# Expert weights loaded as whole matrices of 2 MB into pairs of ring stages, with the gate's halves ahead of the up matrix's

**Profile.** One profiled execution on the slowest core, in us unless ns is written; L12 is line 12 of the kernel. 1 busy time (PEld: TensorE's weight loads), 2 busy tenths in 40 slices (PEclk: granted clock), 3 DMA queues, 4 the chain that ended last, 5 costly groups with the idle time before them and its releaser, 6 DMA issues.

```text
span 1162.5 us, 15417 instructions
## 1 busy us (share of the span) xinstructions
PE 1094.4 (94%) x5621; PEld 858.4 (74%) x5621; DVE 851.3 (73%) x1208; ACT 680.4 (59%) x1003; POOL 355.5 (31%) x433
## 2 busy tenths in 40 slices
PE   5999999999879999889789999999999999999995
PEld 4999999889658777768567777777777777666663
DVE  6645354454676776667868998988988988888893
ACT  6424232222465655543567787787877877777783
POOL 2323333233421111121204424434344343222220
PEclk9999999999999999999899999999999999999999
DMA  8012030302301122323699999999999999999972
GB/s 244 2 54 55 19 92 1 91 19 91 128 6 45 66 92 91 127 92 121 252 392 375 370 377 373 372 375 374 369 376 379 361 370 362 367 356 367 373 308 46
DMA packets 77403, 253.64 MB, mean 218 GB/s; under 512 B 18832, under 2 KB 43408, under 8 KB 52752
## 3 DMA queue, kind: packets, MB, share of 16 engines
q1 hardware_dynamic: 70160, 235.85, 54.4%
q0 software_dynamic: 7168, 16.79, 6.2%
HBM read 240.03 MB, written 20.97 MB: 225 GB/s over the span
## 4 chain that ended last, share of the span: by engine, by line
PE 40%; DMA 10%; DVE 3%; ACT 1%; issue 1%; POOL 1%; POOLq 0%; SPq 0%; ACTq 0%; DVEq 0%
DMA raw<-in_w_gate 9%; PE banks L2115 8%; PE banks L2117 8%; PE banks L2116 8%; PE banks L2132 4%; PE banks L2134 4%; PE banks L2136 4%; PE banks L2091 1%; DVE wlo L2036 1%; PE banks L2100 1%; ACT whi L1985 1%; DMA xn_rows<-hn 0%; DMA out<-y_sb,table_i 0%; PE banks L1656 0%; PE banks L1658 0%
## 5 line engine op out<-in xcount | busy, mean ns | idle before, releaser
L2036 DVE TENSOR_TENSOR wlo<-raw,whi 128x2048 fp32r<-128x2048 f32 x190 | 427.9, 2287 | 52.2 <-ACT whi L1985 52.1
L1985 ACT CAST whi<-raw 128x2048 fp32r<-128x2048 f32 x188 | 354.0, 1910 | 39.9 <-DMA raw<-in_w_gate 24.1
L2115 PE MATMUL banks<-whi,rT_hi 128*96 128x512 f32 x512 | 206.6, 403 | 7.2 <-DVE wlo L2036 6.3
L1967 POOL DMA_INDIRECT out<-y_sb,table_i x32 | 149.2, 4663 | 202.4 <-ACT y_sb L2003 197.2
L2117 PE MATMUL banks<-whi,rT_lo 128*96 128x512 f32 x512 | 202.6, 396 | 0.0
L2116 PE MATMUL banks<-wlo,rT_hi 128*96 128x512 f32 x512 | 201.5, 394 | 0.0
L2115 PEld LDWEIGHTS banks<-whi,rT_hi 128*96 128x96 f32 x512 | 82.8, 162 | 42.9 <-DVE wlo L2036 7.3
L2117 PEld LDWEIGHTS banks<-whi,rT_lo 128*96 128x96 f32 x512 | 82.8, 162 | 36.3 <-issue 0.5
L2116 PEld LDWEIGHTS banks<-wlo,rT_hi 128*96 128x96 f32 x512 | 83.3, 163 | 31.2 <-issue 0.3
L1958 POOL DMA_INDIRECT rows<-xn_rows,table_i x30 | 50.0, 1666 | 182.3 <-PE banks L2091 182.3
L871 ACT ACTIVATE qk_sq<-banks 128x256 f32<-128x256 f32 x32 | 12.3, 385 | 129.8 <-PE banks L1514 129.8
(11 more groups left out here) (250 smaller groups left out, 2037.3 us busy)
## 6 DMA issues: line engine op xcount, KB each, us to landing
raw<-in_w_gate SPq DMA_DIRECT2D x64, 1024.0 KB, 23.8
raw<-in_w_up SPq DMA_DIRECT2D x64, 1024.0 KB, 24.1
raw<-in_w_down SPq DMA_DIRECT2D x64, 1024.0 KB, 27.4
c_raw<-in_w_in SPq DMA_DIRECT2D x12, 512.0 KB, 3.7
q_raw<-in_w_in SPq DMA_DIRECT2D x12, 512.0 KB, 6.2
x_stage<-in_x SPq DMA_DIRECT2D x8, 512.0 KB, 6.6
wo_raw<-in_w_out SPq DMA_DIRECT2D x2, 2048.0 KB, 7.7
h_sb<-in_x SPq DMA_DIRECT2D x8, 512.0 KB, 5.2
```

Of the source, the lines that this page charges most:

```text
L1967: pool.indirect_dma_start(out=s.out_rows, out_offset=bass.IndirectOffsetOnAxis(ap=s.table_i[:, e:e + 1], axis=0), in_=s.y_sb[e % 2][:], in ...
L1985: act.copy(s.w_hi[i % HI][:], s.raw[i % RING][:]).then_inc(s.hi_ready, 1)
L2036: dve.tensor_tensor(s.w_lo[i % RING][:], s.raw[i % RING][:], s.w_hi[i % HI][:].bitcast(F32), ALU.subtract).then_inc(s.lo_ready, 1)
L2115: pe.matmul(o, s.rT_hi[e % 2][:, c, :], hi[:, c4, :], start=(c == 0), stop=False)
```

**Old kernel.**

- time, median of 3 runs: 1164.49 us (1161.64 to 1164.96)
- time of the profiled execution: 1164.27 us
- span of the core in its profile: 1162.5 us
- TensorE busy: 1094.4 us, 94%
- VectorE busy: 851.3 us, 73%
- ScalarE busy: 680.4 us, 59%
- GpSimd busy: 355.5 us, 31%
- moved by DMA: 253.64 MB, mean 218 GB/s

**Task.**

```python
def expert_block(args):                       # rows of the tokens that chose expert e
    xb, e = args
    return (jax.nn.silu(xb @ w_gate[e]) * (xb @ w_up[e])) @ w_down[e]
# w_gate, w_up: (32, 1024, 512); w_down: (32, 512, 1024); float32, 2 MB a matrix
y_assign = out_rows[dest] * sw[:, None].astype(out_rows.dtype)
y = jax.ops.segment_sum(y_assign, st, num_segments=n_tok)
x = x + y
```

**Modification.** A pair of tiles (one whole matrix) gets one transfer of 2 MB into two adjoining stages. The ring has 14 stages, which are 7 pairs, and a pair is loaded again when the second of its tiles is used. The first 14 tiles are still loaded as halves: 0 to 5 in the attention's last units, 6 to 9 near its end, 10 to 13 after the gathers. The order within an expert is gate half 0, gate half 1, up half 0, up half 1, and the waits and the PSUM bank of each tile follow it. A pair signals one semaphore, that of its first stage (`landing`).

```diff
-EARLY = ((), (0,), (1,), (2,), (3, 4), (5,), (6,), ())
+EARLY = ((), (0,), (1,), (2,), (3, 4), (5,), (), ())
-RING = 15
+RING = 14
-        raw = [at(f"raw{r}", 8 + 8 * ((r + 8) % RING), [P, 2048]) for r in range(RING)]
+        pair_at = [8 + 16 * ((k + 4) % (RING // 2)) for k in range(RING // 2)]
+        raw2 = [at(f"raw_pair{k}", pair_at[k], [P, 2, 2048]) for k in range(RING // 2)]
+        raw = [raw2[r // 2][:, r % 2, :] for r in range(RING)]
...
             if q < 4:
-                rows_of = (w_gate, w_up)[q % 2][0, bass.ds(e, 1)].rearrange("a (p c) n -> p (a c) n", c=KC)
-                eng.dma_start(buffer[:].rearrange("p (c n) -> p c n", c=4),
-                              rows_of[:, 4 * (q // 2):4 * (q // 2) + 4, :]).then_inc(done, 16)
+                rows_of = (w_gate, w_up)[q // 2][0, bass.ds(e, 1)].rearrange("a (p c) n -> p (a c) n", c=KC)
+                eng.dma_start(buffer.rearrange("p (c n) -> p c n", c=4),
+                              rows_of[:, 4 * (q % 2):4 * (q % 2) + 4, :]).then_inc(done, 16)
...
+        def load_pair(eng, i):
+
+            e, q = ORDER[i]
+            w, c = ((w_gate, KC), (w_up, KC), (w_down, FC))[q // 2]
+            eng.dma_start(raw2[i % RING // 2][:].rearrange("p a (c n) -> p (a c) n", c=c // 2),
+                          w[0, bass.ds(e, 1)].rearrange("a (p c) n -> p (a c) n", c=c)).then_inc(loaded[i % RING], 16)
+
+        def landing(i):
+
+            return loaded[i % RING if i < RING else i % RING // 2 * 2]
...
-    CONV_KEYS = (7, 11)
+    CONV_KEYS = (6, 10)
...
     def sync(sp):
-        for i in range(RING, len(ORDER)):
-            sp.wait_ge(s.used, i - RING + 1)
-            s.load_tile(sp, i)
+        for i in range(RING, len(ORDER), 2):
+            sp.wait_ge(s.used, i + 1 - RING + 1)
+            s.load_pair(sp, i)
...
             if i >= HI:
-                act.wait_ge(s.loaded[i % RING], s.landed(i))
+                act.wait_ge(s.landing(i), s.landed(i))
                 act.wait_ge(s.used, i - HI + 1)
-                act.copy(s.w_hi[i % HI][:], s.raw[i % RING][:]).then_inc(s.hi_ready, 1)
+                act.copy(s.w_hi[i % HI][:], s.raw[i % RING]).then_inc(s.hi_ready, 1)
...
         def activate(e):
-            act.wait_ge(s.used, PLACE[e, 2] + 1)
+            act.wait_ge(s.used, PLACE[e, 1] + 1)
...
-            if q == 2:
+            if q == 1:
                 pe.wait_ge(rT_lo_ready, 2 * e + 2)
...
-            o = ps[0:SLOTS, gate_banks(e) + q % 2, :]
+            o = ps[0:SLOTS, gate_banks(e) + q // 2, :]
             for c4 in range(4):
-                c = 4 * (q // 2) + c4
+                c = 4 * (q % 2) + c4
```

More of the change, by code:

```diff
@@ L236, in layer_kernel @@
         h_rstd = at("h_rstd", 206.875, [P, 2])
-        raw = [at(f"raw{r}", 8 + 8 * ((r + 8) % RING), [P, 2048]) for r in range(RING)]
-        w_lo = [at(f"wlo{r}", 8 + 8 * ((r + 8) % RING), [P, 2048], F32R) for r in range(RING)]
+        pair_at = [8 + 16 * ((k + 4) % (RING // 2)) for k in range(RING // 2)]
+        raw2 = [at(f"raw_pair{k}", pair_at[k], [P, 2, 2048]) for k in range(RING // 2)]
+        raw = [raw2[r // 2][:, r % 2, :] for r in range(RING)]
+        w_lo = [at(f"wlo{r}", pair_at[r // 2] + 8 * (r % 2), [P, 2048], F32R) for r in range(RING)]
         w_hi = [at(f"whi{k}", 128 + 8 * k, [P, 2048], F32R) for k in range(HI)]
@@ L294, in load_part @@
             if q < 4:
-                rows_of = (w_gate, w_up)[q % 2][0, bass.ds(e, 1)].rearrange("a (p c) n -> p (a c) n", c=KC)
-                eng.dma_start(buffer[:].rearrange("p (c n) -> p c n", c=4),
-                              rows_of[:, 4 * (q // 2):4 * (q // 2) + 4, :]).then_inc(done, 16)
+                rows_of = (w_gate, w_up)[q // 2][0, bass.ds(e, 1)].rearrange("a (p c) n -> p (a c) n", c=KC)
+                eng.dma_start(buffer.rearrange("p (c n) -> p c n", c=4),
+                              rows_of[:, 4 * (q % 2):4 * (q % 2) + 4, :]).then_inc(done, 16)
             else:
                 rows_of = w_down[0, bass.ds(e, 1)].rearrange("a (p c) n -> p (a c) n", c=FC)
-                eng.dma_start(buffer[:].rearrange("p (c n) -> p c n", c=2),
+                eng.dma_start(buffer.rearrange("p (c n) -> p c n", c=2),
                               rows_of[:, 2 * (q - 4):2 * (q - 4) + 2, :]).then_inc(done, 16)
@@ L334, in layer_kernel @@
         s.load_tile, s.load_part = load_tile, load_part
-        s.landed, s.used = landed, used
+        s.landed, s.landing, s.load_pair, s.used = landed, landing, load_pair, used
         s.at, s.in_slot, s.entry, s.places_a, s.chosen_a = at, in_slot, entry, places_a, chosen_a
@@ L983, in split_hi @@
             def split_hi(i):
-                act.wait_ge(s.loaded[i], s.landed(i))
-                act.copy(s.w_hi[i][:], s.raw[i][:]).then_inc(s.hi_ready, 1)
+                act.wait_ge(s.landing(i), s.landed(i))
+                act.copy(s.w_hi[i][:], s.raw[i]).then_inc(s.hi_ready, 1)
             square_x(0)
@@ L1334, in split_lo @@
                 dve.wait_ge(s.hi_ready, i + 1)
-                dve.tensor_tensor(s.w_lo[i % RING][:], s.raw[i % RING][:], s.w_hi[i % HI][:].bitcast(F32),
+                dve.tensor_tensor(s.w_lo[i % RING][:], s.raw[i % RING], s.w_hi[i % HI][:].bitcast(F32),
                                   ALU.subtract).then_inc(s.lo_ready, 1)
@@ L2286, in body @@
             for c in range(KC):
-                pe.wait_ge(spare_loaded[c // 4], i * 32 + 32)
                 for g in range(2):
-                    w = s.raw[2 * (c // 4) + g][:].rearrange("p (c n) -> p c n", c=4)
+                    pe.wait_ge(spare_loaded[g], i * 32 + 32)
+                    w = s.raw[2 * g + c // 4].rearrange("p (c n) -> p c n", c=4)
                     ins = pe.matmul(ps[0:SLOTS, g, :], s.spare_xT[:, c, :], w[:, c % 4, :], start=(c == 0), stop=(c == KC - 1))
@@ L2298, in body @@
                 pe.wait_ge(spare_loaded[2], i * 32 + 32)
-                w = s.raw[4 + c // 2][:].rearrange("p (c n) -> p c n", c=2)
+                w = s.raw[4 + c // 2].rearrange("p (c n) -> p c n", c=2)
                 for n in range(2):
```

**Forecast.** In the expert stage TensorE and full DMA run close together, and late in it the loads lag. Sum: 1164.5 + 2.9 (cushion) + 1.1 (pairs) = 1168.5 us, range 1161 to 1178; chances 0.14 faster, 0.40 within 0.3%, 0.46 slower.

**Outcome.** New time over old: 1.0061, so slower.

| | before | changed |
|---|---|---|
| time, median | 1163.95 us (4 runs) | 1171.14 us (4 runs, 1169.0 to 1173.48) |
| ratio, 95% interval | | 1.0061 [1.0045, 1.0078] |
| profiled execution | 1164.27 us | 1169.0 us |
| span in its profile | 1162.5 us | 1167.2 us |

The account below looks back on a forecast made before the run.

Parts of the forecast that it names:

- Balance of TensorE and DMA: Expert stage: TensorE, at 17.66 us per expert, is busy for all of 700 to 800 while DMA is full at 374 GB/s.
- Fewer transfers save nothing: Weight loads: same bytes in half as many transfers; a deep queue already hides the fixed cost, so nothing comes off the path.
- Order and waits cost nothing: Within an expert: the order of gate and up adds no wait; activation and second half of token rows stay where they stood.
- Lost cushion: One tile fewer is loaded ahead of the expert stage, which puts the end of the loads back by 2.9 us.
- The pair as a unit: Pairs requested only when their second tile is used, usable only when both halves landed: 1.1 us at the thin-queue start.
- The faster transfer: Runs of 16 KB lift the transfer rate 1% or more over 560 us (5.6 us), also returning 2.4 us: 1162 us.
- Scatters held up: On the long side, longer runs could hold up the scatters sharing the queues; range left open to 1178 us.

**Why the prediction was right, and which of its steps were not.**

Forecast were 1168.5 us and "slower" as the likeliest, and 1171.1 us came (ratio 1.0061 [1.0045, 1.0078]). The direction and the range held. The two terms of the sum, 2.9 us for a tile fewer loaded ahead and 1.1 us for pairs asked for late and usable only whole, were sized the wrong way round. That their sum of 4.0 us came near the 7.2 us measured is partly luck: the one error took back some of the other, and the range was 17 us wide.

**Main cause.** Most of the 7.2 us is the price of the 2 MB pairs: with single loads, and all else as in the changed kernel, the time was 1.0009 [0.9993, 1.0025] of that before. A matrix that arrives as one transfer is used only when all of its 2 MB are in, so ScalarE's rounding of the first half begins about one half later than with a transfer for each half. Each of its 16 KB packets holds one partition's part of both halves, so the first half itself is not complete before the last packets. (A tile is one half, 1 MB; an expert has six, and TensorE takes 2.94 us for one.) While the loads were well ahead this was free. Late in the stage, where the lead is used up, it stalls TensorE some 30 us earlier than before: in the profiled execution at tile 132, by 2.2 us of idling and then 3.41 us at half clock, which cost 1.7 us more. With 0.5 us over the ten tiles ahead of it that makes 4.5 us of the 4.7 us by which that profile's span is longer.

The experiment that shows it keeps two 1 MB transfers, requested together: landing apart they cost 1.0018 [1.0003, 1.0032]; with ScalarE held until both had landed, 1.0029 [1.0015, 1.0043] in one timing and 1.0063 [1.0039, 1.0086] in another, with TensorE stalled at tile 132 in both traces (2.08 and 0.74 us). These timings were made apart, on different chips, and the first two intervals overlap, so the traces carry more of the weight. By that wait alone TensorE's time from tile 8 to tile 186 rose from 531.1 to 533.8 and 532.7 us; the changed kernel took 533.7 to 534.5 us, the kernel before 529.0. Over tiles 140 to 180 TensorE began a tile with a mean of 6.7 tiles' worth of weights landed beyond those it had used where halves landed apart, and with 7.7 and 7.5 where both were waited for; the changed kernel had 7.5 to 7.7. So the bytes were there, and 0.8 to 1.0 of a tile of lead, some 2.4 to 2.9 us of TensorE's time, could not be used.

The Trainium skill, "DMA: Bandwidth & Descriptors", section "Why a DMA increments its semaphore by 16 and not by 1", says that an intermediate value of a transfer's semaphore does not tell which bytes have landed; the trace agrees so far as ScalarE began on tile 132 only after the whole 2 MB transfer, at 967.26 us.

**Balance of TensorE and DMA: right.** The forecast rested on TensorE at 17.66 us an expert beside a full DMA. In the changed kernel TensorE took 17.65 us, and DMA moved 375 GB/s from 700 to 800, against 374.

**Fewer transfers save nothing: right.** Half as many requests moved neither the rate nor the pace in the middle of the stage (the same figures).

**Order and waits cost nothing: right, within the spread.** Single loads with a ring of 14 and one tile fewer ahead gave 1.0006 [0.9990, 1.0021], and with the new order as well 1.0009 [0.9993, 1.0025].

**Lost cushion, forecast 2.9 us: too large.** One tile fewer ahead, alone, cost 1.0014 [1.0001, 1.0028], 1.6 us of 1164.9; the kernels that combined it with the shallower ring and the order came out at 0.7 and 1.0 us. The first interval alone holds 2.9 us, but the mean of the three kernels' 36 runs is 1.0 us above that of the kernel before. The step that failed took the end to be tied byte for byte to the loads. In the trace with only the tile fewer, the loads caught up half of it by tile 18 (11.8 tiles' worth ahead, against 12.3 before); with the shallower ring they did not (11.4), so why the missing tile costs less than its own 2.9 us stays open.

**The pair as a unit, forecast 1.1 us at the thin start: too small, and half of it misplaced.** The figure had no row behind it. The late request does cost bytes at the start: from 595 to 605 us DMA moved 331 GB/s against 418 before, and at tile 18 the changed kernel's loads were 10.4 to 10.8 tiles' worth ahead, against 11.5 with single loads. But TensorE loses nothing there: both kernels' tiles run 0.07 us apart from tile 8 to tile 120. What must land whole is paid for about 370 us later, where the lead over TensorE is gone. Pairs cost, beyond the other parts of the change, 5.6 to 8.4 us by ratios of different timings (1.0061, 1.0081 and 1.0057 for the changed kernel, against 1.0009 for the same kernel with single loads), and 3.5 to 4.3 us by the traces' tiles 8 to 186 (533.7 to 534.5 against 530.2). The late request is about 1 us of that: halves asked for together and landing apart gave 1.0018 where single loads, timed beside them, gave 1.0009.

**The faster transfer, named as the strongest way to a better time: worth little, and mostly not of the long runs.** By the DMA records between 640 and 950 us a packet of 16 KB took 0.671 us and one of 8 KB 0.338 us, 0.8% less per byte, and the changed kernel moved 106.8 MB of weights between them where the kernel before moved 106.1 MB (+0.6%). But 1 MB loads asked for in pairs took 0.336 to 0.337 us per 8 KB packet as well, so most of the 0.8% came without 16 KB runs. The forecast wanted 1% or more over the stage to pay; bytes were not short at tile 132, a finished pair was.

**Scatters held up: not seen.** They landed in 13.0 us against 13.1. The gathers of token rows took 11.4 us against 9.3, and TensorE's waits for gathered rows came to 0.3 us in all.

**What stays open.** Whether one 2 MB transfer in 16 KB runs costs something beyond landing as one: in one timing the changed kernel was slower than two 1 MB halves waited for together (1.0081 [1.0061, 1.0100] against 1.0029 [1.0015, 1.0043]), in the next it was not (1.0057 against 1.0063), and one transfer in 8 KB runs lay between (1.0039 [1.0023, 1.0055]). The loads of the changed kernel were up to half a tile further behind at tile 18 than those of the waited halves (10.4 to 10.8 tiles' worth ahead against 10.8 and 10.9), which may be part of it. The traces kept of the changed kernel are of executions of 1166.7 to 1169.0 us; the slower ones, up to 1175.5 us, left none, so what they add is not seen.

**What to carry to other kernels.**

Where the transfer queue is already full, merging two loads does not bring the bytes sooner, but it makes the first of them wait for the last: price it as one half's transfer time off the lead of the engine that consumes first. Such a loss shows in the consumer's time only where that lead runs out, so look for the place late in the stage at which the consumer begins to wait for loads. To see what is lost earlier, count the bytes landed beyond those used. Before a cushion is taken for the cause, take it away alone: here it was about 1.6 us of 7.

**What the runs showed of the hardware.**

A stall of TensorE can cost twice: after 2.2 us of idling at 969 to 972 us its granted clock was at 0.50 for 3.41 us, 1.7 us more, and after 2.08 us at the same tile in a trace with both halves waited for it fell as well. Shorter stalls in a second trace of the changed kernel (0.57 us at tile 132, 1.24 us at tile 162) had no such fall behind them.

Beside 16 KB packets the median gather of token rows took about 2 us longer: 11.4 and 11.2 us in two traces of the changed kernel, against 9.1 to 9.3 in all eight traces with 8 KB packets, that of 2 MB transfers in 8 KB runs among them (9.2). The scatters took 12.9 to 13.6 us beside the first and 13.0 to 13.2 us beside the others.
